# Twelve slots a step, modulation in four column groups, and four dense units a layer moved into the GLA fronts

## The diff under test

- The last round of a step gave `Y`, with the alpha product and the value product side by side, and a 13th slot turned the alpha part by two transposes. Now eight products in slot 11 give the alpha part turned already (operands swapped) and the value part, and there are 12 slots.
- The modulation products of a group of 512 columns, eight accumulating into the same two PSUM rows, are now two sets of four, each of the four into rows 32i and 32i+1. Four ScalarE copies bring the rows to SBUF, and a product with a constant of two columns (`C_PICK`) sums and turns them. The sets stand at 12 beats in layer 0 instead of 48. The rows have a place of their own in SBUF, zeroed once.
- `gv` 2 and 3 and `qd` 0 and 1 leave the filler of the RWKV stage (24 units to 20) and are projected in the four GLA fronts, each behind the unit that was there. In each front VectorE now computes the GLA states behind level 1 instead of ahead of level 0.

```diff
-SLOTS = 13
+SLOTS = 12
...
-         ("k", 3), ("r", 3), ("v", 3), ("gq", 1), ("g", 2), ("gk", 0), ("gk", 1), ("gv", 0), ("g", 3), ("gv", 1),
-         ("gv", 2), ("gv", 3), ("qd", 0), ("qd", 1)]
+         ("k", 3), ("r", 3), ("v", 3), ("g", 2), ("gq", 1), ("gk", 0), ("gk", 1), ("gv", 0), ("g", 3), ("gv", 1)]
...
-GLA_KEYS = {(0, 0): ("gg", 1), (0, 1): ("mg", 0), (1, 0): ("mg", 1), (1, 1): ("mg", 2)}
+GLA_KEYS = {(0, 0): (("gg", 1), ("gv", 2)), (0, 1): (("mg", 0), ("gv", 3)), (1, 0): (("mg", 1), ("qd", 0)),
+            (1, 1): (("mg", 2), ("qd", 1))}
...
-        for i in range(MOD_GROUPS * KT):
-            work[(2 * i + 1) * BEATS // (2 * MOD_GROUPS * KT)].append((("mod", i // KT), i % KT))
+        for i in range(2 * MOD_GROUPS):
+            work[(2 * i + 1) * BEATS // (4 * MOD_GROUPS)].append((("mod", i // 2), i % 2))
...
+    for r in range(0, P, 32):
+        c[r, C_PICK] = c[r + 1, C_PICK + 1] = 1.0
...
 # TensorE, modulation
-                if k % 2 == 0:
-                    grown["w"] = unit(2)
-                    unit_done()
                 at = grown["at"]
-                last = mm(psum[0:2, at:at + 512], sc[:, k, :], grown["w"][:, k % 2, :], k == 0, k == KT - 1)
-                if k == KT - 1:
+                for i in range(4):
+                    if i % 2 == 0:
+                        w = unit(2)
+                        unit_done()
+                    last = mm(psum[32 * i:32 * i + 2, at:at + 512], sc[:, 4 * k + i, :], w[:, i % 2, :], k == 0, k == 1)
+                if k == 1:
...
-                    last = tr(psum[:, at + 2 * i:at + 2 * i + 2], mod_row(j)[:, P * i:P * i + P], 2)
+                    last = mm(psum[:, at + 2 * i:at + 2 * i + 2], mod_row(j)[:, P * i:P * i + P],
+                              con[:, C_PICK:C_PICK + 2], True, True)
...
 # TensorE, rounds
                         for u in range(4):
-                            last = mm(psum[:, at + P * u:at + P * u + P], TT[:, u // 2, u % 2, :], gbuf(q, "J")[:, u, :],
-                                      True, True)
+                            d, h = u // 2, u % 2
+                            mm(psum[half(h), at + P * d:at + P * d + P], gbuf(q, "J")[:, u, 0:64], TT[:, d, h, :], True, True)
+                        for u in range(4):
+                            last = mm(psum[:, at + 256 + 64 * u:at + 320 + 64 * u], TT[:, u // 2, u % 2, :],
+                                      gbuf(q, "J")[:, u, 64:128], True, True)
                         done(last, "Y")
-                    elif j == 12:
-                        pe.wait_ge(act_ta.sem, act_ta[l, q])
-                        at = new("TaT", 1, "act")
-                        for d in range(2):
-                            last = tr(psum[:, at + P * d:at + P * d + P], gbuf(q, "J")[:, d, :])
-                        done(last, "TaT")
...
 # TensorE, GLA front (ScalarE alike)
-                        project(l, GLA_KEYS[p, d])
+                        for it in GLA_KEYS[p, d]:
+                            project(l, it)
...
 # ScalarE, modulation and rounds
-                copy(("modrow", l, j), mod_row(j), psum[0:2, at:at + 512])
+                for i in range(4):
+                    ins = nc.scalar.activation(mod_row(j)[32 * i:32 * i + 2, :], psum[32 * i:32 * i + 2, at:at + 512], ACT.Copy)
+                ins.then_inc(act_e.sem, act_e.mark(("modrow", l, j)))
...
-                        J = gbuf(q, "J").rearrange("p (w d) x -> p w (d x)", w=2)
-                        src = bank("Y").rearrange("p (u w x) -> p w u x", u=4, w=2)
-                        nc.scalar.activation(J[:, 0, :].rearrange("p (u x) -> p u x", u=4), src[:, 0, :, :],
-                                             ACT.Copy).then_inc(act_ta.sem, act_ta.mark(l, q))
-                        copy(("Y", l, p, s), J[:, 1, :].rearrange("p (u x) -> p u x", u=4), src[:, 1, :, :])
-                    elif j == 12:
-                        copy(("TaT", l, p, s), flat("K")[:, 0:256], bank("TaT", 256))
+                        src = bank("Y")
+                        copy(("TaT", l, p, s), flat("K")[:, 0:256], src[:, 0:256])
+                        copy(("Y", l, p, s), flat("J")[:, 256:512], src[:, 256:512])
...
 # VectorE, GLA front: the body of states() is unchanged
-                        gates([GLA_KEYS[p, d]])
-
-                        dve.wait_ge(filled.sem, filled[("gs", l, p, d)])
...
+                        gates(GLA_KEYS[p, d])
+
+                        def states():
+                            dve.wait_ge(filled.sem, filled[("gs", l, p, d)])
...
                             if j + 2 < 7:
                                 level(j + 2)
+                            if j == 1:
+                                states()
```

More of the change, by code:

```diff
@@ L107, in unit_order @@
         for it, k in beat:
-            if it[0] == "mod" and k % 2 == 0:
-                order.append((l + 1, ("mod", 4 * it[1] + k // 2)))
+            if it[0] == "mod":
+                order += [(l + 1, ("mod", 4 * it[1] + 2 * k + i)) for i in range(2)]
             elif it[0] != "mod" and k == 0:
@@ L112, in unit_order @@
     order += [(l, it) for it in END_ITEMS + REST_ITEMS]
-    order += [(l, it[pd]) for pd in GLA_KEYS for it in (GLA_KEYS, GLA_LEVEL) if pd in it]
+    for pd in GLA_KEYS:
+        order += [(l, it) for it in (*GLA_KEYS[pd], GLA_LEVEL[pd])]
     order += [(l, it) for it in MLA_MERGE]
@@ L155 @@
 C_ID, C_ONES, C_BD, C_ROT, C_COS, C_SIN, C_BIAS = 0, 128, 256, 384, 416, 928, 1440
-C_SAME, C_OFF, C_I32 = 1448, 1704, 1832
-NC = 1864
+C_SAME, C_OFF, C_I32, C_PICK = 1448, 1704, 1832, 1864
+NC = 1866
 def constant_table():
@@ L247, in mod_row @@
         def mod_row(j):
-            return con[0:2, C_COS + 512 * (j % 2):C_COS + 512 * (j % 2) + 512]
+            return small_of(MR + 512 * (j % 2), 512)
         def v(name, i=0, p=slice(0, P)):
@@ L316, in build @@
         P1, P2, P3, XO, X64, Q64, X128, Q128, T64 = 0, 256, 512, 768, 896, 960, 1024, 1152, 1280
+        MR = 1408
         XOT = Q128
@@ L416, in build @@
         act_ma = signal("act_ma")
-        act_ta = signal("act_ta")
         dve_h = signal("dve_h")
@@ L432, in build @@
         dve_rkr = signal("dve_rkr")
+        dve_rows = signal("dve_rows")
         dve_xt = signal("dve_xt")
@@ L495, in _ @@
                     ol, (old, oi) = STREAM[n - RING]
-                    if old == "mod" and oi % 4 < 3:
-                        sp.wait_ge(used.sem, used[(ol, oi)])
+                    if old == "mod" and oi % 4 < 2:
+                        sp.wait_ge(used.sem, used[(ol, oi // 4)])
                     elif old == "mod":
@@ L617, in mod_product @@
                     book["held"].add(grown["at"] // 512)
-                if k % 2 == 0:
-                    grown["w"] = unit(2)
-                    unit_done()
                 at = grown["at"]
-                last = mm(psum[0:2, at:at + 512], sc[:, k, :], grown["w"][:, k % 2, :], k == 0, k == KT - 1)
-                if k == KT - 1:
+                for i in range(4):
[4 more added lines that the diff above has]
+                if k == 1:
                     last.then_inc(filled.sem, filled.mark(("modrow", l, j)))
-                    release(at)
-                elif k % 2 == 1:
-                    last.then_inc(used.sem, used.mark((l, 4 * j + k // 2)))
+                    book["held"].discard(at // 512)
+                else:
+                    last.then_inc(used.sem, used.mark((l, j)))
             def project_some(l, it, tiles):
@@ L679, in _ @@
             for j in range(MOD_GROUPS):
-                for k in range(KT):
+                for k in range(2):
                     mod_product(0, j, k)
@@ L937, in tail @@
                         head_sums(("omean", l, p), o_sum[p % 2], "dve")
-                    elif j == 12:
+                    elif j == 11:
                         pe.wait_ge(dve_osq.sem, dve_osq[l, p])
@@ L948, in beat @@
                             mod_product(l + 1, it[1], k)
-                            if k == 2 and it[1]:
+                            if k == 0 and it[1]:
                                 mod_turn(l + 1, it[1] - 1)
@@ L964, in _ @@
                             prep(q + 1)
-                        if q % 5 == 2 and q // 5 + 1 < PAIRS and j == 11:
+                        if q % 5 == 2 and q // 5 + 1 < PAIRS and j == 10:
                             key_norm(q // 5 + 1)
@@ L1240, in mod_out @@
                 at = place(("modrow", l, j))
-                copy(("modrow", l, j), mod_row(j), psum[0:2, at:at + 512])
+                for i in range(4):
+                    ins = nc.scalar.activation(mod_row(j)[32 * i:32 * i + 2, :], psum[32 * i:32 * i + 2, at:at + 512], ACT.Copy)
+                ins.then_inc(act_e.sem, act_e.mark(("modrow", l, j)))
             act.wait_ge(s_con, 16)
+            act.wait_ge(dve_rows.sem, dve_rows[0])
             for j in range(MOD_GROUPS):
@@ L1377, in beat @@
                     for it, k in next(work):
```

(42 more changed lines are left out.)

## What the kernel has to compute

```python
def layer_forward(x, cvec, lp, ctx):
    proj, gate = adaln_project(x, cvec, lp['norm_g'], lp['w_mod'], lp['b_mod'], lp['w_in'])
    (rw_r, rw_k, rw_v, rw_wd, rw_ad, rw_g, gl_q, gl_k, gl_v, gl_ad, gl_g,
     ml_qd, ml_kvd, ml_kpe, ml_g, merge) = jnp.split(proj, IN_SPLITS, axis=-1)
    ...
    o_a, st_rw = rwkv7_branch(...)
    o_b, st_gla = gla_branch(...)
    ...
    y_a = (o_a * jax.nn.silu(rw_g)) @ lp['rw_out']
    y_b = (o_b * jax.nn.silu(gl_g)) @ lp['gla_out']
    y_c = (o_c * jax.nn.silu(ml_g)) @ lp['mla_out']
    g_a, g_b, g_c = jnp.split(jax.nn.sigmoid(merge), N_BRANCH, axis=-1)
    y = (g_a * y_a + g_b * y_b + g_c * y_c) @ lp['w_out']
    return x + gate * y, (ckv, ml_kpe, st_rw, st_gla)
```

## The kernel as it stood

| what | value |
|---|---|
| time, median of 3 (lowest to highest) | 2876.8 us (2872.22 to 2880.01) |
| profiled execution, its own time | 2877.9 us |
| its span | 2876.1 us |
| mean granted TensorE clock, share of full speed | 0.969 |
| busy: TensorE / its weight loads | 2639.6 us (92%) / 1578.9 us (55%) |
| busy: VectorE / ScalarE | 1201.6 us (42%) / 988.7 us (34%) |
| chain that ended last, share of TensorE | 73% |
| TensorE busy, 100 to 700 us, each 100 us (RWKV, layer 0) | 91.5 to 95.0 us |
| TensorE busy, 1600 to 2100 us, each 100 us (RWKV, layer 1) | 93.0 to 94.1 us |
| TensorE busy and clock, 800 to 900 us (GLA, layer 0) | 81.0 us, 0.86 |
| TensorE busy and clock, 2200 to 2300 us (GLA, layer 1) | 79.9 us, 0.85 |
| modulation products, ring,sc, 192 instructions of 512 columns | 97.1 us busy, 8.9 us idle before, on the weight stream |
| data moved by DMA over the span | 141.33 MB |

### One profiled run, no edit

How to read it: one execution, slowest core, us unless ns; L and a number is a source line. 1 busy time by engine, 2 the same in 40 slices (tenths; PEclk the granted TensorE clock), 3 DMA queues, 4 the chain that set the end, 5 groups by cost and what they waited for, 6 DMA issues and landing times.

```text
span 2876.1 us, 68114 instructions
## 1 busy us (share of the span) xinstructions
PE 2639.6 (92%) x30092; PEld 1578.9 (55%) x30092; DVE 1201.6 (42%) x3073; ACT 988.7 (34%) x2110; POOL 28.6 (1%) x58
## 2 busy tenths in 40 slices
PE   8999899899978889999999999999988788999997
PEld 2555555555555455555555656656655455555554
DVE  1455555454456334111124555555445634421112
ACT  1343444443354444100014445444344445320000
POOL 0000000000000000000000000000000000000000
PEclk9999999999988999999999999999999899999998
DMA  8111111101110000222321000000010000012221
GB/s 312 45 36 43 46 38 42 46 34 46 54 31 28 23 8 23 97 73 67 94 87 38 24 20 25 26 24 26 24 39 24 28 31 8 23 54 67 73 75 63
DMA packets 35924, 141.33 MB, mean 49 GB/s; under 512 B 4592, under 2 KB 4624, under 8 KB 35248
## 3 DMA queue, kind: packets, MB, share of 16 engines
q1 hardware_dynamic: 31968, 115.82, 12.4%
q0 software_dynamic: 3664, 21.14, 2.1%
HBM read 129.97 MB, written 6.98 MB: 48 GB/s over the span
## 4 chain that ended last, share of the span: by engine, by line
PE 73%; ACT 8%; DVE 6%; issue 3%; POOL 0%; ACTq 0%; DVEq 0%
PE psum L563 69%; PE psum L566 4%; ACT tmp L1492 1%; DVE tmp L1525 1%; ACT tmp L1216 1%; DVE tmp L1517 1%; DVE tmp L1514 1%; ACT acts L1216 1%; ACT L1211 1%; DVE tmp L1521 0%; ACT L1303 0%; DVE tmp L1863 0%; ACT L1413 0%; ACT tmp L1207 0%; DVE tmp L1614 0%
## 5 line engine op out<-in xcount | busy, mean ns | idle before, releaser
L563 PE MATMUL psum<-hT,ring 128*128 128x128 f32 (+1 forms) x3904 | 1197.0, 450 | 12.2 <-DVE hT L1522 7.6
L563 PEld LDWEIGHTS psum<-hT,ring 128*128 128x128 f32 x3904 | 584.2, 193 | 374.2 <-issue 349.9
L563 PE MATMUL psum<-tmp 64*32 64x32 f32 (+7 forms) x9984 | 583.6, 249 | 67.4 <-DVE tmp L1517 24.2
L563 PEld LDWEIGHTS psum<-tmp 64*32 64x32 f32 (+4 forms) x9984 | 444.2, 136 | 194.9 <-issue 74.6
L1216 ACT ACTIVATE acts<-psum 128x128 f32<-128x128 f32 (+4 forms) x378 | 120.7, 334 | 528.0 <-PE psum L563 527.9
L1216 ACT ACTIVATE tmp<-psum 128x512 f32<-128x512 f32 (+6 forms) x366 | 183.9, 504 | 231.3 <-PE psum L566 190.9
L563 PEld LDWEIGHTS psum<-acts 32*32 32x32 f32 (+2 forms) x12480 | 142.6, 107 | 214.6 <-issue 106.0
L563 PE MATMUL psum<-acts 32*32 32x32 f32 (+2 forms) x12480 | 184.3, 195 | 36.8 <-issue 16.0
L563 PE MATMUL psum<-acts,ring 128*128 128x512 f32 (+1 forms) x768 | 210.8, 434 | 0.0
L566 PE MATMUL psum<-con_sb,tmp 128*128 128x128 f32 x760 | 129.4, 287 | 62.0 <-DVE tmp L1517 29.1
L1517 DVE TENSOR_TENSOR tmp<-tmp,psum 128x640 f32<-128x640 f32 x32 | 26.3, 821 | 375.4 <-ACT tmp L1504 205.6
(11 more groups left out here) (159 smaller groups left out, 1996.3 us busy)
## 6 DMA issues: line engine op xcount, KB each, us to landing
ring<-units SPq DMA_DIRECT2D x218, 512.0 KB, 3.5
small_sb<-small POOLq DMA_DIRECT2D x2, 3072.0 KB, 11.6
hT<-xT POOLq DMA_DIRECT2D x1, 2560.0 KB, 12.4
tmp<-xT POOLq DMA_DIRECT2D x8, 320.0 KB, 4.5
x_keep<-hT POOLq DMA_DIRECT2D x8, 320.0 KB, 4.6
tmp<-x_keep POOLq DMA_DIRECT2D x8, 320.0 KB, 3.4
yT<-acts POOLq DMA_DIRECT2D x8, 320.0 KB, 3.2
new_rw<-tmp POOLq DMA_DIRECT2D x8, 128.0 KB, 2.2
```

The source lines that it names most:

```text
L563: return nc.tensor.matmul(out, lhsT, rhs, start=start, stop=stop, skip_group_check=True)
```

## Expected

The prediction took TensorE to bound the stages where most of the change acts. Its terms, -65 + 8 - 30 - 25 - 8 = -120 us, gave 2757 us, range 2715 to 2805 us, with 0.95 on faster by over 0.3%.

## Timing with the edit

The kernel needs nearly the same time, 0.41% less.

The changed kernel takes 2867.2 us (median of 14 runs, 2852.6 to 2874.8) against 2876.6 us of the kernel before (14 runs, 2872.2 to 2880.0). The ratio of the means is 0.9959, interval 0.9946 to 0.9973. By the medians the change gained 9 us, by the means 12 us, where 120 us were forecast. The profiled execution took 2857.67 us, one of the faster ones, so the two profiled spans differ by 20 us.

The account below looks back on a forecast made before the run.

Parts of the forecast that it names:

- bound by TensorE's work: RWKV stage: TensorE is busy 91 to 95% of each stretch, so filler work there is paid in full.
- Layer 1 against layer 0 as the proof that filler is paid in full: RWKV stage: three pairs take 457.7 us in layer 0, 417.5 in layer 1; modulation products explain 35 of the 40 us.
- Four dense units a layer leave the stage, and 65 us of their 71 come back: RWKV stages: 8 units of 8.9 us leave; 65 us return, since thinner filler bares some waits of the rounds.
- The GLA fronts that take the units in: GLA fronts: added units mostly fill idle time and speed up transposes; about +1 us a front, 8 in all.
- Modulation products in four column groups, -30 us in the stage: Modulation of layer 1: 48 products become 12 overlapping sets of four, -34 us, less 4 for added ScalarE copies.
- The same products ahead of layer 0, -8 us: Start of the kernel: the same faster modulation products save 8 us, until the stream of weights binds.
- The 13th slot dropped, -25 us: RWKV rounds: transposes and the wait ahead, 0.44 + 0.47 us, leave 40 steps; two thirds taken, -25 us.
- The other side: Whole kernel: no column overlap, bared round latency and longer GLA fronts end at 2890 us; slower was given 0.02.

## Afterwards

### Why the prediction was wrong

**The main cause.** The RWKV stage was forecast as bound by TensorE's work, so that what leaves comes back nearly one for one. That step failed: 120 us were to come back there and 27 us did, and the kernel gained 9 us. With the full change the work at the full clock over 19 steps a layer fell by 87 us (an estimate from busy time and granted clock), but TensorE's idle time rose by 26 us and the time lost to the lower clock level by 41 us, and 20 us were gained. The run that shows it is the changed kernel with about 69 us of zero products put into beats (a slot's place for filler) without dense work: it took 2873.0 us instead of 2867.2, while the idle time fell from 99 to 59 us and the granted clock of the two stages rose from 0.95 and 0.95 to 0.98 and 1.00. The dense tiles between the rounds weren't only work; they bridged the time in which ScalarE and VectorE bring a round's result to SBUF, and with them the clock stayed at 2.4 GHz for longer: in 19 steps a layer it stood at 1.2 GHz for 31 us before and for 113 us after. Behind a gap of 2.66 us, 18 instructions that take 2.81 us at the full clock took 5.49 us. The 14 timed runs of the changed kernel spread over 22 us, where the kernel before spreads over 8 us, and go with the clock: 2874.8 us at a mean clock of 0.962 and 2852.6 us at 0.970. The Trainium skill, "TensorE: Matmul & The Clock Gate", section "A second HAM failure mode: psum-queue depth-cycling", tells of another kernel, with bf16 products, in which frequent short idle times between groups of products make the clock alternate between its levels, so that throughput suffers although a product at the full level is as fast as ever. The traces agree: the clock fell 21 times in the 38 steps, each time in or shortly behind a wait of 0.8 to 2.7 us, against 8 times in the kernel before.

**Layer 1 against layer 0 as the proof that filler is paid in full.** Three pairs of heads took 40.2 us more in layer 0 than in layer 1, and layer 0's modulation products for them came to 35 us, which the prediction took as proof that every us of filler is paid. With these products in column groups and nothing else changed, TensorE had 34 us less to do in layer 0's stage (38 us saved, 4 us of turning products added), and its three pairs still took 457.2 us instead of 457.7; with one copy a group they took 447.0 us. So the comparison said what adding products to filled beats costs, if that, and nothing on what taking them away gives back.

**Four dense units a layer leave the stage, and 65 us of their 71 come back.** Too high by a factor of two: with this part alone the RWKV stages were 32 us shorter, idle time in 19 steps a layer rose by 31 us and the clock cost by 15 us. The GLA fronts that take the units in were forecast at +8 us (the terms give 0.6 us a front, 5 us in all); the GLA stages became 16 us longer in that run and 13 us in the full change. The size was too low, the mechanism was right in part. The wait of 3.63 us ahead of the transposes went, the transposes ran in 0.71 us instead of 1.33, and the clock of the GLA stage between 800 and 900 us went from 0.86 to 1.00. Of the wait of 2.69 us ahead of the first level 1.66 us stayed, and a new one of 1.33 us came at the level behind the states. With this part alone the kernel took 2862.7 us instead of 2874.0, 11 us less.

**Modulation products in four column groups, -30 us in the stage.** The overlap of four was right: 50.5 us of busy time became 12.5. The rest was not: with this part alone the kernel took 2867.2 us instead of 2874.0, and 6 of these 7 us are the start's. The Trainium skill, "TensorEngine Tiling (Array Packing)", section "Theoretical Speedup", gives a speedup of up to 4 times for a dimension of at most 32; the trace shows 4.0. The price of the copies was wrong: 4 us were set for them, and they cost 16 us. ScalarE makes four copies of 0.59 us one after another, 2.39 us, and five times a product of the next round stood still for 2.6 to 2.7 us until they were done, 13.2 us in sum. It waited for the PSUM bank of the rows and not for a result: the edit gives that bank back without marking it as just used, so it is the next one given out. With one copy a group the same part took 2851.1 us instead of 2867.2. How the 16 us split between the early reuse of the bank and ScalarE's time is open. What then still lacks of the saved 38 us went the way of the main cause.

**The same products ahead of layer 0, -8 us.** The start gained 6.5 us, about as forecast.

**The 13th slot dropped, -25 us.** The sign was wrong: with this part alone the kernel took 2890.0 us, 16 us more than before. The forecast took away the two transposes and their wait and put the new product at the price of the old one, without a reason. It costs more than old product and transposes together: 1.52 us against 0.99 + 0.21 us without tails, 13 us over 40 steps. Eight of its sixteen instructions stream only 64 columns, but each needs its own weights of 128 columns, and eight such loads took 0.97 us with 128 streamed columns and 0.97 us with 64. The Trainium skill, "TensorE: Matmul & The Clock Gate", section "LDWEIGHTS (loading the stationary operand)", says that the load's time goes by the columns of the weights; the trace agrees, with 0.97 us for eight loads of 128 columns and 0.42 us for eight of 64.

**The other side.** The strongest way to a slower kernel, 2890 us, put the missing gain on the latency of the rounds laid bare, on fronts that grow by a full unit less 3.6 us of idle time and on column groups that don't overlap. The first was a good part of what happened, the other two didn't happen. Its time isn't added up: eight such fronts (5.3 us each) and the copies make 46 us more, so 2890 us has 33 us of gain in it that isn't named. Nothing in it, nor in the sum, priced TensorE's clock in the RWKV stage.

**What stays open.** By the medians the three parts alone sum to -2 us and together they give -9 us; by the ratios it is +1 and -12 us. The intervals together leave about 8 us of noise, so an interplay is likely but hardly clear of it, and its cause wasn't tested. How the 26 us of idle time and the 41 us of clock split by cause in the full change is only read from the trace: the clock fell behind gaps, and a slower round makes the next gap other than it was.

### What to carry to other kernels

Filler that hides a chain of small products does two jobs, and a stage that is 93% busy can still be bound by the chain; before taking filler out, look at which waits would stand bare, and put a product of zeros into empty beats to see whether TensorE's work is paid there at all. When a product is made faster, count what has to empty it: three copies more a group cost 16 us here, of the 38 us that the products saved. Look also at which PSUM bank is handed out next, since a product that gets a bank still being emptied waits for it. When a product is split, count the weight loads, not the columns.

### What the runs showed of the hardware

- Four products with two-column weights that write to four groups of PSUM rows, 32 apart, ran in 1.04 us, as one did (1.02 us).
- In small products weight loads set the pace: eight instructions with 128-column weights took 1.16 us with 128 streamed columns and 1.10 us with 64, their loads 0.97 us. Eight loads of 64-column weights took 0.42 us.
- A ScalarE copy of 2 rows x 512 takes 0.59 us, as long as one of 128 rows x 512 (0.60 us), so more rows in a copy cost nothing here and more copies did.
- More work made TensorE's clock faster: with zero products in otherwise empty beats the granted clock of a stage rose from 0.95 to 1.00, and in layer 1 509 instead of 488 us of busy time fitted into a stretch that was 1 us longer.
- Short waits were enough for the lower clock: in the two RWKV stages of the changed kernel it fell 21 times, in or shortly behind waits of 0.8 to 2.7 us, and stood at the lower level for 113 of 1096 us. Not every such wait did it: behind the one of 2.66 us that ended at 503.82 us it stayed up.
